# Feed-forward of a two-layer decoder trunk: the long and the short passes of a weight piece are put into another order on TensorE

## The chip, the cores and the metric

The kernel runs on one core of one Trainium2 chip. The metric is device microseconds of one execution of the whole program. Inside the core five engines run programs of their own and meet only in semaphores: TensorE (PE in the profile, with its weight loads as PEld), VectorE (DVE), ScalarE (ACT), GpSimd (POOL) and SyncE (SP), which here issues the transfers from HBM.

## The reference, cut to what matters

Two layers, each a mixer of three attentions and a feed-forward, on 256 rows of 1024 columns in float32. The change lies in the feed-forward alone:

```python
def _swiglu(x, w_gate, w_up, w_down):
    hid = jax.nn.silu(jnp.einsum('bsd,df->bsf', x, w_gate)) * jnp.einsum('bsd,df->bsf', x, w_up)
    return jnp.einsum('bsf,fd->bsd', hid, w_down)

def reference(...):
    x = _layer_norm(x, ln_in_g, ln_in_b)
    for l in range(DEPTH):          # DEPTH = 2
        mix = _mixer(x, ...)
        x = _layer_norm(DN_ALPHA * x + mix, ln1_g[l], ln1_b[l])
        ffn = _swiglu(x, w_gate[l], w_up[l], w_down[l])
        x = _layer_norm(DN_ALPHA * x + ffn, ln2_g[l], ln2_b[l])
    return x
```

`w_gate` and `w_up` are 1024 by 2816, `w_down` is 2816 by 1024.

## The kernel before

**Split numbers.** A float32 weight w is split in two: `w_hi`, a cast to the format that TensorE multiplies, and `w_lo` = w - `w_hi`. Activations are split likewise into a hi and a lo part. A product is made of three passes: hi by hi, hi by lo and lo by hi.

**Pieces of weights.** Weights arrive in pieces of at most 128 by 2048 numbers. SP starts a piece's transfer into one of three `raw` buffers (line 886), ACT casts it into `w_hi` (line 996), DVE subtracts and so fills `w_lo` (line 1147); there are five slots for `w_hi` and `w_lo`. `hi_done` and `lo_done` count finished casts and subtractions. TensorE gives a slot back through `piece_used`, or through `filled` of a bank that it finished with that piece.

**The feed-forward.** The 2816 hidden columns are done in 11 chunks c of 256. A chunk has two pieces of gate and up weights, (gu, c, 0) and (gu, c, 1), one for each half of the 1024 rows over which is summed, and one piece of down weights. Chunks 2 to 10, nine in each layer, are "turned": the weights are the stationary operand, so the hidden values come out with the hidden columns on the partitions. A turned chunk has two blocks j, 128 hidden columns each, and each block two parts, gate and up. Block 0 gathers its sums in banks 4 and 5, block 1 in banks 6 and 7, always the same banks from chunk to chunk.

For one piece and one block there are two passes of 8 matmuls each. The **long** pass multiplies `w_hi` with hi and lo activations side by side, 512 columns (line 1474). The **short** pass multiplies `w_lo` with the hi activations, 256 columns (line 1477). Below, L0 and S0 are the long and the short pass of block 0, L1 and S1 those of block 1.

When a block's banks are complete (`filled`), DVE adds the two column halves of each bank with a reduction (line 1265, which also reports the bank as `drained`), ACT applies silu (line 1115), DVE multiplies gate by up (line 1270), ACT casts the result to its hi part (line 1117) and DVE subtracts for the lo part (line 1273, which counts `hid_lo_done`). In the plan these steps are called `hidden_turned`. The down product of a chunk (lines 1433 to 1454, seen as line 1448) waits for `hid_lo_done`.

**Order.** A program written out in Python (`write_plan`) makes one list of steps; each engine walks through that list and issues its own part, so every engine's order is fixed. `prepare(i)` puts casts and subtractions of coming pieces into the list. Within a layer the down product of chunk c - 1 stands behind chunk c, for c up to 8. Behind chunk 9 there is none: chunk 10 follows at once, and then come the down products of chunks 8, 9 and 10 for the first 128 rows (t = 0), then for the other 128 (t = 1). Meanwhile the layer norm of the first 128 rows runs on DVE and ACT (`statistics`, line 1288, and `scale`, line 1376), and TensorE turns the new x of these rows (`turn_x`, line 1491) before the last down product of t = 1:

```python
            for c in range(FFN_CHUNKS - HELD, FFN_CHUNKS):
                ...
                if c == last and t == TT - 1 and layer < DEPTH - 1:
                    turn_x(0, 0)
                down(c, t, t == TT - 1)
```

A block's first long pass overwrites its banks, so before it TensorE waits until both have been drained by the last user (`take`).

Of the kernel before, what the change touches and what calls it, by code (L numbers as in the profile page):

```python
# [28 lines left out]
D_MODEL, SEQ, DEPTH = 1024, 256, 2  # L29
# [9 lines left out]
TT = SEQ // P  # L39
# [25 lines left out]
ACT_SLOTS = [[0, 1, 2, 3], [4, 5, 6, 7]]  # L65
# [71 lines left out]
def write_plan(orders, base):  # L137

    plan = []
    count = Counts()  # L140
# [35 lines left out]
    freed = [0]  # L176
# [16 lines left out]
    def finish_lo():  # L193

        if half_split:
            plan.append(("lo", half_split.pop(), (1,)))


    release = {}
    attending = [False]  # L200
# [11 lines left out]
    def prepare(i):  # L212

        if half_split and half_split[0] <= i:
            finish_lo()
        while lo_waiting and lo_waiting[0] <= i:
            split_lo()
        if attending[0]:
            start_lo()
        elif ahead[0]:  # L220
            split_lo()
        if not hi_held[0] and not weigh_next[0]():
            free_hi()
# [45 lines left out]
    turned = {}  # L269
# [28 lines left out]
    for layer, order in enumerate(orders):  # L298
# [185 lines left out]
        for c in range(2, len(QKV)):  # L484
# [3 lines left out]
            use = [dense_bank() if c > 3 else bank(2 * (c % 2) + t) for t in range(TT)]  # L488
# [69 lines left out]
        hid = {}  # L558
# [9 lines left out]
                hid[c, t] = use  # L568
                plan.append(("hidden", c, t, use, count.next("hid")))

        def gate_up_turned(c, j, half, use):
            i = at[("gu", c, half)]
            prepare(i)
            plan.append(("mm_turned", i, j, half, use, [turned[t, half] for t in range(TT)]))
            if j:
                release[i] = ("filled", use[1]) if half else ("used", count.next("used"))
                freed[0] += 1
            if half:
                plan.append(("hidden_turned", c, j, use, count.next("hid"), count.next("hid_turned")))
                for t in range(TT):  # L580
                    turned["h", c, t] = ("hid_lo_done", count.n["hid_turned"])

# [15 lines left out]
        for t in range(TT):  # L598
            for c in range(2):
                use = gu_bank()  # L600
# [11 lines left out]
        last = FFN_CHUNKS - 1  # L612
        for c in range(2, FFN_CHUNKS):
            use = [[bank(4 + 2 * j + part) for part in range(2)] for j in range(2)]
            for half in range(2):
                for j in range(2):
                    attending[0] = c == last - 1 and half == 1
                    gate_up_turned(c, j, half, use[j])
                    if (c, half, j) == (last, 1, 1):
                        plan.append(("root_table",))  # L620
                    finish_lo()
            attending[0] = False
            if c < FFN_CHUNKS - HELD + 1:
                for t in range(TT):
                    down(c - 1, t, t == TT - 1)
# [27 lines left out]
def trunk(nc, d):  # L653
# [9 lines left out]
    with ExitStack() as ctx:  # L663
# [6 lines left out]
        bank = [ctx.enter_context(nc.psum_tensor(f"bank{b}", [P, 512], F32)) for b in range(8)]  # L670
# [6 lines left out]
        act_parts = sb("act_parts", [P, KT, 2, SEQ], F32R)  # L677
        hi = {"act": act_parts[:, :, 0, :], "y": sb("y_hi", [P, 6, SEQ], F32R)}
# [85 lines left out]
        filled = [sem(f"filled{b}") for b in range(8)]  # L764
        drained = [sem(f"drained{b}") for b in range(8)]
        hi_done = sem("hi_done")
# [52 lines left out]
        def wait_lo(engine, i):  # L819

            engine.wait_ge(lo_done, 2 * (i + 1))
# [560 lines left out]
        def _(pe):  # L1382
# [9 lines left out]
            for step in PLAN:  # L1392
                kind = step[0]
                if kind == "warm":
                    for _ in range(step[1]):
                        pe.matmul(bank[1][:, 0:SEQ], logf_hi[:, 0, :], logf_lo[:, :, :].rearrange("p t n -> p (t n)"),
                                  start=True, stop=True)
                elif kind == "spread_rows":
                    pe.wait_ge(rows_hi_done, 1)
                    pe.wait_ge(rows_lo_done, 1)  # L1400
                    for a, uses in enumerate(step[1]):
                        for j, use in enumerate(uses):
                            out, done = take(use)
                            r = 2 * a + j
                            for p, part in enumerate((rows_hi, rows_lo)):
                                ins = pe.matmul(out[:, :], row_pick[:, r:r + 1].broadcast_to([P, P]), part,
                                                start=p == 0, stop=p == 1)
                            ins.then_inc(done, 1)
                    pe.wait_ge(ident_loaded, 16)
                elif kind == "turn_rows":  # L1410
                    _, t, k0, nk, use = step
# [4 lines left out]
                    out, done = take(use)  # L1416
                    for k in range(nk):
                        ins = pe.transpose(out[:, k * P:(k + 1) * P], source("x", 0, k0 + k, t), ident)  # L1418
                    ins.then_inc(done, 1)
                elif kind == "first_mm":  # L1420
                    _, t, q, use, rows = step
# [3 lines left out]
                    for k in range(2):  # L1425
                        at_k = 2 * q + k
                        pe.wait_ge(drained[rows[k][0]], rows[k][1])
                        ins = pe.matmul(bank[use[0]][:, :], merged[t][:, at_k * P:(at_k + 1) * P],  # L1428
                                        first_raw[q][:, k, :], start=at_k == 0, stop=at_k == KT - 1)
                    if q == QUARTERS - 1:  # L1430
                        ins.then_inc(filled[use[0]], 1)
                if kind == "mm":
                    _, i, t, (lhs, slots), outs, frees, (lb, ln), full = step
                    _, nk, cols = pieces[i]
# [3 lines left out]
                    wh = weights(w_hi, i, HI_SLOTS).rearrange("p (k n) -> p k n", k=nk)  # L1438
                    wl = weights(w_lo, i, HI_SLOTS).rearrange("p (k n) -> p k n", k=nk)
# [3 lines left out]
                    for o, (use, c0, width, start, stop) in enumerate(outs):  # L1443
                        for k, at_k in enumerate(slots):
                            xh = hi[lhs][:, at_k, t * P:(t + 1) * P]
                            xl = lo[lhs][:, at_k, t * P:(t + 1) * P]
                            for p, (a, w) in enumerate(((xh, wh), (xh, wl), (xl, wh))):
                                ins = pe.matmul(bank[use[0]][:, 0:width], a, w[:, k, c0:c0 + width],  # L1448
                                                start=start and k == 0 and p == 0,
                                                stop=stop and k == nk - 1 and p == 2)  # L1450
# [2 lines left out]
                    if frees:  # L1453
                        ins.then_inc(piece_used, 1)
                elif kind == "mm_turned":
                    _, i, j, half, use, ready = step
                    for b, n in ready:
                        pe.wait_ge(drained[b], n)
                    wait_lo(pe, i)
                    wh = weights(w_hi, i, HI_SLOTS).rearrange("p (k n) -> p k n", k=4)  # L1460
                    wl = weights(w_lo, i, HI_SLOTS).rearrange("p (k n) -> p k n", k=4)
                    if half == 0:
                        for part in range(2):
                            take(use[part])
                    blocks = [(part, k, slice(part * 256 + j * P, part * 256 + (j + 1) * P))
                              for part in range(2) for k in range(4)]
                    lengths = (False, True) if half and j == 0 else (True, False)
                    for long in lengths:
                        begins = half == 0 and long
                        ends = half == 1 and long == lengths[1]  # L1470
                        for part, k, cols in blocks:
                            out, at_k = bank[use[part][0]], ACT_SLOTS[half][k]
                            if long:
                                ins = pe.matmul(out[:, :], wh[:, k, cols], act_parts[:, at_k, :, :],  # L1474
                                                start=begins and k == 0, stop=ends and k == 3)
                            else:
                                ins = pe.matmul(out[:, 0:SEQ], wl[:, k, cols], hi["act"][:, at_k, :],  # L1477
                                                start=begins and k == 0, stop=ends and k == 3)
                            if ends and k == 3:
                                ins.then_inc(filled[use[part][0]], 1)  # L1480
                    if j and not half:
                        ins.then_inc(piece_used, 1)
                elif kind == "turn":
                    _, src, buf, k0, nk, t, dst, dk, use, (what, r), idx = step
# [4 lines left out]
                    out, done = take(use)  # L1489
# [3 lines left out]
                elif kind == "turn_qk":  # L1493
# [5 lines left out]
                    out, done = take(ev["bank"])  # L1499
# [4 lines left out]
                elif kind == "forget_sum":  # L1504

                    _, layer, use = step
# [130 lines left out]
```

## Time and profile before

| what | value |
|---|---|
| median of 3 runs | 829.08 us (828.97 to 829.12) |
| the profiled execution, its own time | 829.22 us |
| its span, first to last instruction | 827.4 us |
| TensorE busy | 816.9 us, 99% of the span |
| VectorE busy | 536.0 us, 65% |
| ScalarE busy | 445.1 us, 54% |
| the hardware DMA queue, share of 16 engines | 54.4% |
| mean granted TensorE clock | 0.998 |

The busy shares say which engine has the least room over the whole program. Ends of matmuls are modelled and each matmul's row overlaps the next one's start, so a share of 99% doesn't say that a matmul couldn't be faster. In the chain of work that ended last, every piece begins where the one before it ended.

### The profile page before, as it was taken

How to read it: one execution, taken by the hardware profiler on the slowest of the kernel's cores; microseconds unless marked ns; L12 is line 12 of the kernel's file. 1: busy time of each engine (PE TensorE's matmuls, PEld its weight loads, DVE VectorE, ACT ScalarE, POOL GpSimd, SP SyncE). 2: the span in 40 equal slices, each digit the busy share in tenths (PEclk: the TensorE clock that was granted, in tenths of full speed). 3: DMA queues.
4: the chain of work that ended last, by engine and by line, in shares of the span. 5: the costliest groups of instructions: out<-in, count | busy, mean ns of one | idle time of the engine just before them, and what ended most of it. 6: DMA issues, size and time to landing. Idle time of an engine off the chain costs nothing.

```text
span 827.4 us, 11236 instructions
## 1 busy us (share of the span) xinstructions
PE 816.9 (99%) x4302; PEld 683.0 (83%) x4302; DVE 536.0 (65%) x783; ACT 445.1 (54%) x639; POOL 50.6 (6%) x91
## 2 busy tenths in 40 slices
PE   8999999999999999999999999999999999999996
PEld 5888888888888888888889788878888888888885
DVE  8665656475776767566767656564686767576764
ACT  4667767645455344434448677666454544434431
POOL 0022230000000000000000414100000000000000
PEclk9999999999999999999999999999999999999999
DMA  8854444566458565654437543437754675656511
GB/s 297 287 179 141 140 140 129 180 230 218 135 155 312 195 200 160 223 181 154 152 114 246 180 152 107 148 103 251 238 195 143 212 255 160 225 176 197 166 45 51
DMA packets 93501, 148.34 MB, mean 179 GB/s; under 512 B 3460, under 2 KB 54916, under 8 KB 93448
## 3 DMA queue, kind: packets, MB, share of 16 engines
q1 hardware_dynamic: 93296, 147.54, 54.4%
q8 instruction: 35, 0.57, 0.3%
q14 instruction: 18, 0.15, 0.0%
q10 hardware_dynamic: 152, 0.07, 0.0%
HBM read 146.56 MB, written 1.05 MB: 178 GB/s over the span
## 4 chain that ended last, share of the span: by engine, by line
PE 96%; DVE 2%; ACT 1%; issue 0%; DMA 0%; DVEq 0%
PE bank L1448 63%; PE bank L1474 16%; PE bank L1477 8%; PE bank L1428 2%; PE bank L1582 1%; PE bank L1491 1%; PE bank L1572 1%; PE bank L1560 1%; PE bank L1536 1%; PE bank L1501 1%; DVE w_lo L1147 1%; ACT prob_t_squares L1100 0%; DMA prob_t_squares<-in_norms 0%; DVE x L1376 0%; PE bank L1418 0%
## 5 line engine op out<-in xcount | busy, mean ns | idle before, releaser
L1147 DVE TENSOR_TENSOR w_lo<-raw,w_hi 128x2048 fp32r<-128x2048 f32 (+5 forms) x182 | 310.4, 1715 | 95.7 <-ACT w_hi L996 95.5
L1448 PE MATMUL bank<-w_hi,act_parts 128*128 128x512 f32 (+2 forms) x1120 | 349.8, 384 | 0.0
L996 ACT CAST w_hi<-raw 128x2048 fp32r<-128x2048 f32 (+3 forms) x140 | 253.9, 1814 | 101.3 <-PE bank L1477 57.9
L1448 PEld LDWEIGHTS bank<-w_hi,act_parts 128*128 128x128 f32 x1120 | 207.6, 188 | 38.4 <-issue 1.7
L1448 PE MATMUL bank<-w_lo,act_parts 128*128 128x512 f32 (+2 forms) x560 | 211.4, 378 | 0.0
L1474 PE MATMUL bank<-act_parts,w_hi 128*128 128x512 f32 x576 | 140.4, 391 | 0.0
L1474 PEld LDWEIGHTS bank<-act_parts,w_hi 128*128 128x128 f32 x576 | 105.7, 188 | 20.4
L1448 PEld LDWEIGHTS bank<-w_lo,act_parts 128*128 128x128 f32 x560 | 105.4, 188 | 16.9 <-issue 0.2
L1448 PE MATMUL bank<-w_hi,y_hi 128*128 128x512 f32 x240 | 94.9, 395 | 0.0
L1448 PE MATMUL bank<-w_lo,y_hi 128*128 128x512 f32 x240 | 93.6, 390 | 0.0
L1448 PE MATMUL bank<-w_hi,y_lo 128*128 128x512 f32 x240 | 93.5, 390 | 0.0
L1265 DVE TENSOR_REDUCE act_fns<-bank 128x256 f32<-128x512 f32 x72 | 48.0, 687 | 51.0 <-PE bank L1474 50.8
L1477 PEld LDWEIGHTS bank<-act_parts,w_lo 128*128 128x128 f32 x576 | 76.2, 191 | 4.2
L1477 PE MATMUL bank<-act_parts,w_lo 128*128 128x256 f32 x576 | 77.5, 282 | 0.0
L1448 PEld LDWEIGHTS bank<-w_hi,y_lo 128*128 128x128 f32 x240 | 45.1, 188 | 9.6
L1115 ACT ACTIVATE act_fns<-act_fns 128x256 f32<-128x256 f32 x36 | 15.1, 420 | 70.2 <-DVE act_fns L1265 70.2
L1448 PEld LDWEIGHTS bank<-w_hi,y_hi 128*128 128x128 f32 x240 | 45.1, 188 | 9.2 <-issue 0.3
L1448 PEld LDWEIGHTS bank<-w_lo,y_hi 128*128 128x128 f32 x240 | 45.2, 188 | 8.4
L1055 ACT ACTIVATE shared<-shared,neg_max 128x128 f32<-128x128 f32 (+3 forms) x64 | 33.8, 531 | 18.9 <-DVE neg_max L1216 13.8
L1074 ACT ACTIVATE shared<-shared,rdenom 128x128 f32<-128x128 f32 (+1 forms) x64 | 25.7, 449 | 27.8 <-DVE rdenom L1236 27.7
L941 POOL TENSOR_TENSOR rope_cos<-stages,tables 128x128 f32<-128x128 f32 (+1 forms) x16 | 10.8, 674 | 429.2 <-ACT stages L1019 429.1
L1162 DVE TENSOR_TENSOR qk_parts<-bank,qk_parts 128x512 fp32r<-128x512 f32 (+1 forms) x24 | 14.4, 601 | 31.1 <-ACT qk_parts L1025 31.1
(137 smaller groups left out, 556.2 us busy)
## 6 DMA issues: line engine op xcount, KB each, us to landing
raw<-in_w_in SPq DMA_DIRECT2D x42, 1024.0 KB, 5.3
raw<-in_w_gate SPq DMA_DIRECT2D x44, 512.0 KB, 4.1
raw<-in_w_up SPq DMA_DIRECT2D x44, 512.0 KB, 5.2
raw<-in_w_down SPq DMA_DIRECT2D x22, 1024.0 KB, 5.0
raw<-in_w_o SPq DMA_DIRECT2D x8, 1024.0 KB, 5.2
raw<-in_w_in SPq DMA_DIRECT2D x8, 768.0 KB, 4.6
raw<-in_w_pa SPq DMA_DIRECT2D x4, 768.0 KB, 4.4
raw<-in_w_pc SPq DMA_DIRECT2D x4, 768.0 KB, 4.4
```

What stands on the lines that cost most here:

```text
L941: link(pool.tensor_tensor(rc, v, c4, ALU.mult))
L996: act.copy(weights(w_hi, i, HI_SLOTS), weights(raw, i, RAW_SLOTS)).then_inc(hi_done, 1)
L1055: act.activation(pr, pr, ACT.Exp, bias=neg_max[:, slot:slot + 1], scale=-1.0, accum_out=denom[:, slot:slot + 1]).then_inc(exp_done, 1)
L1074: ins = act.activation(pr, pr, ACT.Identity, scale=rdenom[:, slot:slot + 1])
L1115: act.activation(a[:, 0:256], a[:, 0:256], ACT.Silu).then_inc(silu_done, 1)
L1147: dve.tensor_tensor(weights(w_lo, i, HI_SLOTS)[:, cols], weights(raw, i, RAW_SLOTS)[:, cols], weights(w_hi, i, HI_SLOTS)[:, cols].bitcast( ...
L1162: dve.tensor_tensor(qk_lo[ev["g"] % 2][:, pairs, cols], group_view(bank[b], ev["np"], P), qk_hi[ev["g"] % 2][:, pairs, cols].bitcast(F32), ...
L1265: dve.tensor_reduce(a[:, part * SEQ:(part + 1) * SEQ], bank[b][:, :].rearrange("p (h n) -> p n h", h=2), mybir.AxisListType.X, ALU.add).th ...
L1428: ins = pe.matmul(bank[use[0]][:, :], merged[t][:, at_k * P:(at_k + 1) * P], first_raw[q][:, k, :], start=at_k == 0, stop=at_k == KT - 1)
L1448: ins = pe.matmul(bank[use[0]][:, 0:width], a, w[:, k, c0:c0 + width], start=start and k == 0 and p == 0, stop=stop and k == nk - 1 and p ...
L1474: ins = pe.matmul(out[:, :], wh[:, k, cols], act_parts[:, at_k, :, :], start=begins and k == 0, stop=ends and k == 3)
L1477: ins = pe.matmul(out[:, 0:SEQ], wl[:, k, cols], hi["act"][:, at_k, :], start=begins and k == 0, stop=ends and k == 3)
```

## The change

In each piece of gate and up weights the passes of the two blocks are put together. In the first piece both long passes come first and then both short ones: L0 L1 S0 S1, where before it was L0 S0 L1 S1. In the second piece both short passes come first, then both long ones: S0 S1 L0 L1, where before it was S0 L0 L1 S1. One step of the plan is now one pass instead of two. A long pass waits for `hi_done` of its piece alone; before, `lo_done` was waited for ahead of both passes. Block 0's `hidden_turned` still stands behind L0 in the plan, block 1's behind the last pass of block 1.

```diff
-        def gate_up_turned(c, j, half, use):
+        def gate_up_turned(c, half, use):
+
             i = at[("gu", c, half)]
-            prepare(i)
-            plan.append(("mm_turned", i, j, half, use, [turned[t, half] for t in range(TT)]))
-            if j:
-                release[i] = ("filled", use[1]) if half else ("used", count.next("used"))
-                freed[0] += 1
+            for n, long in enumerate((not half, bool(half))):
+                for j in range(2):
+                    if j == n:
+                        prepare(i)
+                    plan.append(("mm_turned", i, j, half, use[j], long, [turned[t, half] for t in range(TT)]))
+                    if half and long:
+                        plan.append(("hidden_turned", c, j, use[j], count.next("hid"), count.next("hid_turned")))
+            release[i] = ("filled", use[1][1]) if half else ("used", count.next("used"))
+            freed[0] += 1
             if half:
-                plan.append(("hidden_turned", c, j, use, count.next("hid"), count.next("hid_turned")))
                 for t in range(TT):
                     turned["h", c, t] = ("hid_lo_done", count.n["hid_turned"])
...
             for half in range(2):
-                for j in range(2):
-                    attending[0] = c == last - 1 and half == 1
-                    gate_up_turned(c, j, half, use[j])
-                    if (c, half, j) == (last, 1, 1):
-                        plan.append(("root_table",))
-                    finish_lo()
+                attending[0] = c == last - 1 and half == 1
+                gate_up_turned(c, half, [use[j] for j in range(2)])
+                if (c, half) == (last, 1):
+                    plan.append(("root_table",))
+                finish_lo()
...
                 elif kind == "mm_turned":
-                    _, i, j, half, use, ready = step
+                    _, i, j, half, use, long, ready = step
                     for b, n in ready:
                         pe.wait_ge(drained[b], n)
-                    wait_lo(pe, i)
+                    if long:
+                        pe.wait_ge(hi_done, i + 1)
+                    else:
+                        wait_lo(pe, i)
                     wh = weights(w_hi, i, HI_SLOTS).rearrange("p (k n) -> p k n", k=4)
                     wl = weights(w_lo, i, HI_SLOTS).rearrange("p (k n) -> p k n", k=4)
-                    if half == 0:
+                    if half == 0 and long:
                         for part in range(2):
                             take(use[part])
                     blocks = [(part, k, slice(part * 256 + j * P, part * 256 + (j + 1) * P))
                               for part in range(2) for k in range(4)]
-                    lengths = (False, True) if half and j == 0 else (True, False)
-                    for long in lengths:
-                        begins = half == 0 and long
-                        ends = half == 1 and long == lengths[1]
-                        for part, k, cols in blocks:
-                            out, at_k = bank[use[part][0]], ACT_SLOTS[half][k]
...
+                    for part, k, cols in blocks:
+                        out, at_k = bank[use[part][0]], ACT_SLOTS[half][k]
+                        if long:
+                            ins = pe.matmul(out[:, :], wh[:, k, cols], act_parts[:, at_k, :, :],
+                                            start=half == 0 and k == 0, stop=half == 1 and k == 3)
+                            if half and k == 3:
                                 ins.then_inc(filled[use[part][0]], 1)
-                    if j and not half:
+                        else:
+                            ins = pe.matmul(out[:, 0:SEQ], wl[:, k, cols], hi["act"][:, at_k, :],
+                                            start=False, stop=False)
+                    if j and not half and not long:
                         ins.then_inc(piece_used, 1)
```

TensorE's program is the only one that moves; those of DVE, ACT, POOL and SP have the same instructions in the same order, three lines further down in the file on DVE, ACT and SP where code stands behind the edit. On TensorE, this is the second piece of chunk 9 and the first piece of chunk 10 in layer 0, before (a row with waits is the first matmul of a step):

```order
L1477 MATMUL bank<-act_parts,w_lo 128x256 [waits lo_done,drained7,drained6]
L1477 MATMUL bank<-act_parts,w_lo 128x256 x7
L1474 MATMUL bank<-act_parts,w_hi 128x512 x8
L1474 MATMUL bank<-act_parts,w_hi 128x512 [waits lo_done,drained7,drained6]
L1474 MATMUL bank<-act_parts,w_hi 128x512 x7
L1477 MATMUL bank<-act_parts,w_lo 128x256 x8
L1474 MATMUL bank<-act_parts,w_hi 128x512 [waits drained4,lo_done,drained5,drained7]
L1474 MATMUL bank<-act_parts,w_hi 128x512 x7
L1477 MATMUL bank<-act_parts,w_lo 128x256 x8
L1474 MATMUL bank<-act_parts,w_hi 128x512 [waits drained6,lo_done,drained7]
L1474 MATMUL bank<-act_parts,w_hi 128x512 x7
L1477 MATMUL bank<-act_parts,w_lo 128x256 x8
```

The same place now, from S1 of chunk 9's second piece to S0 of chunk 10's first (long matmuls are line 1476, short ones line 1481):

```order
L1481 MATMUL bank<-act_parts,w_lo 128x256 [waits lo_done,drained7,drained6]
L1481 MATMUL bank<-act_parts,w_lo 128x256 x7
L1476 MATMUL bank<-act_parts,w_hi 128x512 [waits hi_done,drained7,drained6]
L1476 MATMUL bank<-act_parts,w_hi 128x512 x7
L1476 MATMUL bank<-act_parts,w_hi 128x512 [waits hi_done,drained7,drained6]
L1476 MATMUL bank<-act_parts,w_hi 128x512 x7
L1476 MATMUL bank<-act_parts,w_hi 128x512 [waits drained4,hi_done,drained5,drained7]
L1476 MATMUL bank<-act_parts,w_hi 128x512 x7
L1476 MATMUL bank<-act_parts,w_hi 128x512 [waits drained6,hi_done,drained7]
L1476 MATMUL bank<-act_parts,w_hi 128x512 x7
L1481 MATMUL bank<-act_parts,w_lo 128x256 [waits lo_done,drained7]
L1481 MATMUL bank<-act_parts,w_lo 128x256 x7
```

Between the end of chunk 9's L1, which fills banks 6 and 7, and chunk 10's L1, which takes them again, there are now 8 long matmuls; before, there were 8 short (S1), 8 long and 8 short. The row that waits for `drained6` and `drained7` is the place.

DVE's program at chunk 9 stays as it was (the wait of each row is on what it consumes); a subtraction of 1024 columns stands between the two blocks:

```order
L1265 TENSOR_REDUCE act_fns<-bank 128x256 [waits filled4]
L1265 TENSOR_REDUCE act_fns<-bank 128x256 [waits filled5]
L1270 TENSOR_TENSOR act_fns<-act_fns 128x256 [waits silu_done,drained5]
L1273 TENSOR_TENSOR y_lo<-act_fns,y_hi 128x256 [waits hid_hi_done]
L1147 TENSOR_TENSOR w_lo<-raw,w_hi 128x1024 [waits hi_done]
L1265 TENSOR_REDUCE act_fns<-bank 128x256 [waits filled6]
L1265 TENSOR_REDUCE act_fns<-bank 128x256 [waits filled7]
```

Nothing moved here, but the instruction that sets `filled5` now stands 8 short matmuls later on TensorE.

## Rows read from the trace of the kernel before

**Rows 1.** The page, busy time: engine, us, share of span, instructions.
```profile
PE 816.9 (99%) x4302; PEld 683.0 (83%) x4302; DVE 536.0 (65%) x783; ACT 445.1 (54%) x639; POOL 50.6 (6%) x91
```

**Rows 2.** All waits: who waited for whom, us in total, times, longest.
```profile
ACT w_hi L996 <- PE bank L1477: 57.9, 17, 3.6
...
PE bank L1491 <- DVE x L1376: 0.4, 1, 0.4
```

**Rows 3.** Chain of waits in order of time, layer 0, chunks 5 and 6.
```profile
316.67 3.65 PE bank L1474 x16
320.33 0.95 PE bank L1477 x8
321.28 5.47 PE bank L1448 x24
326.75 1.81 PE bank L1474 x8
328.56 0.95 PE bank L1477 x8
329.51 1.84 PE bank L1474 x8
331.35 1.91 PE bank L1477 x16
```

**Rows 4.** One chunk's stretch: length, then PE, PEld, DVE, ACT, POOL busy, clock, DMA.
```profile
316.67:333.27 16.60, 16.60 (x90) 14.35 (x89) 10.98 (x11) 7.30 (x8) 0.00 (x0) 1.00 0.61 190
```

**Rows 5.** Timeline of DVE, chunk 8 of layer 0: start, us, [idle before it].
```profile
372.50 1.28 DVE L1265 TENSOR_REDUCE act_fns<-bank 128x256 f32<-128x512 f32 x2
...
376.60 4.49 DVE L1147 TENSOR_TENSOR w_lo<-raw,w_hi 128x2048 fp32r<-128x2048 f32 x2 [1.46 <-ACT w_hi L996]
384.01 0.69 DVE L1265 TENSOR_REDUCE act_fns<-bank 128x256 f32<-128x512 f32 x1 [2.92 <-PE bank L1474]
```

**Rows 6.** Chain of waits, chunks 9 and 10 of layer 0, pieces on TensorE.
```profile
383.05 3.65 PE bank L1474 x16
...
387.65 1.84 PE bank L1474 x8
...
394.20 1.85 PE bank L1474 x8
```

**Rows 7.** Timeline of DVE between chunks 9 and 10 of layer 0.
```profile
384.93 0.69 DVE L1265 TENSOR_REDUCE act_fns<-bank 128x256 f32<-128x512 f32 x1 [0.22 <-PE bank L1474]
...
386.89 1.22 DVE L1147 TENSOR_TENSOR w_lo<-raw,w_hi 128x1024 fp32r<-128x1024 f32 x1
388.03 1.28 DVE L1265 TENSOR_REDUCE act_fns<-bank 128x256 f32<-128x512 f32 x2
```

**Rows 8.** Chain of waits from the end of layer 0 into layer 1.
```profile
396.08 0.70 DVE act_fns L1265
...
398.05 2.28 DVE w_lo L1147
...
403.98 1.92 ACT w_hi L996
...
411.98 0.76 DVE x L1376
...
412.79 0.66 PE bank L1491 x4
...
416.20 0.44 PE bank L1491 x4
```

**Rows 9.** Timeline of DVE: lo part of chunk 10's hidden values, layer 0.
```profile
402.47 0.43 DVE L1273 TENSOR_TENSOR y_lo<-act_fns,y_hi 128x256 fp32r<-128x256 f32 x1 [0.47 <-ACT y_hi L1117]
```

**Rows 10.** Layer 1: DVE between chunks 9 and 10, hidden end, chain's down products.
```profile
793.20 1.28 DVE L1265 TENSOR_REDUCE act_fns<-bank 128x256 f32<-128x512 f32 x2
...
805.76 0.43 DVE L1273 TENSOR_TENSOR y_lo<-act_fns,y_hi 128x256 fp32r<-128x256 f32 x1 [0.47 <-ACT y_hi L1117]
...
803.97 16.36 PE bank L1448 x72
```

More of the change, by code:

```diff
@@ L1466, in _ @@
                               for part in range(2) for k in range(4)]
-                    lengths = (False, True) if half and j == 0 else (True, False)
-                    for long in lengths:
-                        begins = half == 0 and long
-                        ends = half == 1 and long == lengths[1]
-                        for part, k, cols in blocks:
-                            out, at_k = bank[use[part][0]], ACT_SLOTS[half][k]
[L1473 to L1479, printed above, removed]
+                    for part, k, cols in blocks:
[4 more added lines that the diff above has]
+                            if half and k == 3:
                                 ins.then_inc(filled[use[part][0]], 1)
-                    if j and not half:
+                        else:
+                            ins = pe.matmul(out[:, 0:SEQ], wl[:, k, cols], hi["act"][:, at_k, :],
+                                            start=False, stop=False)
+                    if j and not half and not long:
                         ins.then_inc(piece_used, 1)
```

## The prediction, written before the changed kernel had run

> **What bounds the kernel now.** I read the busy shares first: TensorE is busy 99% of the span, the next engine 65% [rows 1]. Then the waits by engine: from the first microseconds on, all that TensorE waits for another engine in 827 us is 0.4 us, once, where it turns the new x at the end of layer 0 [rows 2]. Then one chunk's stretch: TensorE 16.60 of 16.60 us, DVE 10.98, ACT 7.30, clock 1.00 [rows 4]. So the time is TensorE's instruction stream plus its stalls, and the reader should ask two things: does the new order make the stream shorter, and does it make a stall. Two places are tight although the shares don't show it: between chunks 9 and 10, where no down product stands between two uses of the same banks [rows 6, 7], and the layer's end, where the chain of waits leaves TensorE at chunk 10's first reduction and comes back only at the turn of x [rows 8].
>
> **The stream.** The same 32 long and 32 short matmuls stay in each chunk; only neighbours change. A block of 8 long takes 1.81 us after long matmuls (326.75) and 1.84 after short ones (329.51); 16 long after a short take 3.65 = 1.84 + 1.81 [rows 3]. So a change from short to long costs 0.03 us. The down product's 24 matmuls take 5.47 behind S1 [rows 3]; 72 take 16.36 [rows 10], so 24 more cost (16.36 - 5.47) / 2 = 5.445, and the change cost 0.025 there. From long to short there is no price: 8 short take 0.95 behind long ones, 16 take 1.91 [rows 3]. Before, a chunk goes from short to long three times (S0 to L1, S0 to L0, S1 to what follows); now once (S1 to L0). Saved: 0.055 a chunk, 18 chunks, **-0.99 us**. The bounds are 0 (the 0.03 belongs to something else) and twice that.
> By the Trainium skill, page "TensorE: Matmul & The Clock Gate", section "Back-to-back issue gap", the distance between matmuls of a warm array depends on the columns alone, 216 ns for 512; the order would then be free. The rows show 1.81 / 8 = 226 ns and a dependence on the neighbour, so I keep the rows' price; by the page this term would be 0 and the sum 0.99 us higher.
>
> **More waits in the queue.** A turned chunk has 8 steps with waits where it had 4, 72 more in all. A satisfied wait costs nothing that shows: the 16 short of 331.35 have a step's border in the middle and take 1.91, twice 0.955; the 16 long of 316.67 have one too [rows 3]. Price 0. That long passes no longer wait for `lo_done` is worth 0 too: TensorE never waited for it [rows 2].
>
> **Block 0 completes later.** In the second piece S1 now stands ahead of L0, so banks 4 and 5 fill 0.955 us later, and block 0's reductions on DVE with all that is queued behind. Block 1 still completes at the piece's end. In the ordinary chunks slack covers this. In chunk 8 the reductions of banks 6 and 7 end at 373.78 [rows 5], then at 374.74; the next chunk's L1 will ask for them when its L0 ends, at 383.05 - 1.91 - 1.84 - 0.95 = 378.35 [rows 6, 3]. The two subtractions end at 381.09, then 382.05, and DVE sits idle until the next reduction for 2.92 us [rows 5]. ACT's casts there wait for TensorE's slots [rows 2]; SP's transfers hang on the same subtractions and start at most 0.96 later, for pieces used a chunk afterwards. Price 0; without the cover it would be up to 0.96 a chunk.
>
> **The new stall, chunk 9 to 10.** Before, L0 of chunk 9's second piece ended at 383.05 + 1.84 = 384.89 and bank 5's reduction began at 384.93 [rows 6, 7]. DVE then runs block 0's remaining steps, half a subtraction (386.89) and the reductions of banks 6 and 7, which end at 388.03 + 1.28 = 389.31 [rows 7]. Chunk 10's L1 wanted the banks at 390.45: 387.65 + 1.84 + 0.95 [rows 6, 3], 1.1 us of room. Now everything on DVE is 0.955 later: the banks are free at 390.27, seen by TensorE at about 390.32 (0.05 from x ready at 412.74 to the turn at 412.79, [rows 8]). L1 comes behind L0 alone: 387.65 + 1.81 = 389.46. So it waits 0.86, and restarting a drained pipeline costs 0.22, as the turn behind a wait takes 0.66 and the same turn without one 0.44 [rows 8]. Stall **1.06 us**, in each layer (layer 1 has the same places 405.17 later: 388.03 + 405.17 = 793.20, [rows 10]): **+2.12**. Behind the waiting L1 stands the rest of TensorE's program. Bounds: 0.86 without the restart; 1.3 with it doubled.
>
> **The end of layer 0.** From chunk 10's L0 (end 394.20 + 1.85 = 396.05) the chain runs without a gap through DVE and ACT: reductions, subtraction at 398.05, cast at 403.98, x at 411.98, the turn at 412.79 [rows 6, 8], which TensorE is already waiting for [rows 2]. So what shifts that L0 shifts the turn. Chunk 10 now, from 387.65: L0 1.81, stall 1.06, L1 1.81, four short 3.82, L0 1.84, end 398.0: 1.95 later. Of that 1.06 is the stall counted above; the rest, **+0.95 less 0.06 of changes from short to long**, is the later completion. TensorE's own savings in chunk 10 are lost in its wait at the turn, but those of chunks 2 to 9 pull the chain forward. Chunk 10's down product of t = 0 needs `hid_lo_done` at 402.47 + 0.43 + 1.95 = 404.85 [rows 9] and TensorE is through with the 24 matmuls ahead of it at 398.0 + 1.81 + 5.445 = 405.26 (weight loads a little sooner); a small miss would vanish in the wait at the turn.
>
> **Sum.** Layer 0: +1.95 at the turn, less 7 x 0.055 + 0.03 saved up to chunk 9's second piece = +1.54. Layer 1 has no such chain: TensorE's 72 down matmuls start at 803.97 and the hidden lo part is ready at 805.76 + 0.43 [rows 10], with 5.4 us until chunk 10's down product. There +1.06 - 9 x 0.055 = +0.57. Together **+2.1 us**: 829.22, the profiled execution's time, becomes 831.3; the median of the runs, 829.08, is 0.14 lower, so **831.2 us**, or +0.25%.
>
> **Rivals.**
> 1. *Savings don't come* (the page's rule above as a mechanism of this kernel: order is free). Then 1.95 + 1.03 = +2.98: 832.1. Against it: 1.81 and 1.84 repeat in every chunk. Chance 0.10.
> 2. *No stall at chunk 10* (not slower): DVE drains banks 6 and 7 in time. It decides from 0.86 us on: DVE would have to gain that much between 384.93 and 389.31, where its idle time is some half a microsecond (the same step waits 0.47 for ACT in [rows 9]) and the rest is work. Left are 0.95 - 0.99: 829.0, no change. Chance 0.08.
> 3. *The delay at the turn doesn't reach TensorE*, because something else holds the turn back: 2.12 - 0.99 = +1.1: 830.2. Against it: the turn's wait ends on DVE's x [rows 2]. Chance 0.06.
> 4. *Neither delay counts*: -0.99, 828.1, a gain below what can be told. Chance 0.04.
> My forecast has 0.72.
>
> **Range and chances.** A measurement of this kernel can tell about 0.2%, 1.66 us, from no change. The forecast's unknowns are the price of a change from short to long (0 to double: up to 1 us either way) and the restart (about 0.4 either way), together some 1.1. 830.0 to 832.4 takes these and rivals 1 and 3 in, and leaves out 2 and 4. Slower by over 0.2%: rival 1 and nine tenths of the forecast, 0.75. Within 0.2%: the rest of the forecast, rivals 2 and 3 and most of 4, 0.23. Faster: 0.02.
>
> **What would show it.** The waits of TensorE would have a new row of two waits of about 0.85 us each, on DVE's reduction; the wait at the turn grows from 0.4 to about 1.3 us (turn at 412.79 + 1.95 = 414.74, TensorE there at 398.0 + 1.81 + 60 x 0.227 = 413.4). The first reduction of bank 4's idle time grows from 2.92 to about 3.9. A chunk lasts 16.54 instead of 16.60. In chunk 10 of both layers L1 starts about a microsecond after L0's end. The prediction is wrong if the chunk's length moves by more than 0.1 us in either direction, since 18 chunks multiply it, if waits show up in the ordinary chunks, or if DVE's reductions of banks 6 and 7 end by 389.4 on the old scale.

## The result: 831.9 us, 0.33% slower

The changed kernel takes 831.9 us (median of 6 runs, 831.65 to 832.89) against 829.18 us for the kernel before (6 runs, 828.97 to 829.62): ratio 1.0033, interval 1.0023 to 1.0044. That is 2.7 us more; 2.1 had been forecast. The profiled execution took 832.89 us with a span of 831.1 us.

First, all that TensorE waits for in the changed kernel: who waited for whom, us in total, times, longest.

```profile
PE bank L1476 <- DVE act_fns L1268: 1.9, 2, 0.9
PE bank L1399 <- POOL logf_lo L922: 1.3, 1, 1.3
PE bank L1493 <- DVE x L1379: 1.3, 1, 1.3
PE bank L1409 <- DVE w_lo L1323: 0.5, 1, 0.5
```

The first row is new: two waits, one a layer, of a long pass (line 1476 now) on DVE's reduction. The third answers to the one in [rows 2], and has grown from 0.4 to 1.3 us. The second and the fourth stand in the first five microseconds of the program, and the kernel before has them too (1.3 and 0.5). No ordinary chunk has a wait.

Second, an ordinary chunk of the changed kernel: the stretch, its length, busy time of PE, PEld, DVE, ACT and POOL, clock and DMA.

```profile
305.64:322.20 16.56, 16.56 (x90) 14.36 (x89) 10.99 (x12) 7.17 (x7) 0.00 (x0) 1.00 0.59 192
```

16.56 us instead of 16.60 [rows 4]: the regrouping does make TensorE's stream shorter, by 0.04 us a chunk.

Third, the chain of waits through chunks 9 and 10 of layer 0 and on to the turn: start, us, what.

```profile
380.92 3.83 PE bank L1481 x32
384.76 1.85 PE bank L1476 x8
...
386.63 0.70 DVE act_fns L1268
...
388.69 1.13 DVE w_lo L1150
389.82 1.21 DVE act_fns L1268 x2
391.03 0.14 issue
391.17 2.06 PE bank L1476 x8
393.23 3.83 PE bank L1481 x32
397.06 1.85 PE bank L1476 x8
...
400.91 2.29 DVE w_lo L1150
...
414.83 0.76 DVE x L1379
415.59 0.04 issue
415.64 0.66 PE bank L1493 x4
```

Before, the chain stayed on TensorE through chunk 9 and most of chunk 10 and left it at chunk 10's L0 [rows 6, 8]. Now it leaves at chunk 9's L0 (end 386.61), runs through DVE's steps for block 0, half a subtraction and the reductions of banks 6 and 7, and comes back 0.14 us later with chunk 10's L1. Undisturbed, L1 would have ended at 386.61 + 3 x 1.81 = 392.04; it ended at 391.17 + 2.06 = 393.23: a stall of 1.19 us, 0.94 of it idle (from 386.61 + 2 x 1.81 = 390.23 to 391.17) and 0.25 a longer pass (2.06 against 1.81). Then the chain leaves once more at chunk 10's L0, as before. The same two passes in layer 1, chunk 9's L0 and chunk 10's L1:

```profile
791.67 1.85 PE bank L1476 x8
...
798.07 2.09 PE bank L1476 x8
```

There L1 would have ended at 793.52 + 3 x 1.81 = 798.95 and ended at 800.16: a stall of 1.21 us.

To set these terms beside the whole, the two profiles have to be compared from the first turned chunk on, since they differ at the program's start already. Timeline of TensorE, two of its first 512-column matmuls, the kernel before:

```profile
5.33 0.39 PE L1406 MATMUL bank<-w_hi 128*128 128x512 f32 x1
5.56 0.39 PE L1406 MATMUL bank<-w_lo,w_hi 128*128 128x512 f32 x1
```

and the changed kernel, same place, where the program is the same:

```profile
5.38 0.63 PE L1409 MATMUL bank<-w_hi 128*128 128x512 f32 x1
5.80 0.63 PE L1409 MATMUL bank<-w_lo,w_hi 128*128 128x512 f32 x1
```

In the one execution these matmuls start 0.23 us apart, in the other 0.42. The first long matmul of layer 0 comes 1.05 us later (260.21 and 261.26). In the kernels below, all with the same start, it lies between 0.28 us earlier and 1.26 later than before. Three of them have TensorE's program exactly as in the change and move DVE's subtraction alone, and theirs comes 0.04, 0.30 and 1.26 later; so the shift doesn't come from the order of the passes. The other end of the comparison is the last addition of the down product to x (line 1288, now 1291). In the chains of waits, before and after:

```profile
820.36 0.71 DVE x L1288 x2
```

```profile
824.01 0.71 DVE x L1291 x2
```

From the first long matmul to there it is 820.36 - 260.21 = 560.15 us before and 824.01 - 261.26 = 562.75 after: **+2.60 us** in the profiles, +2.7 in the medians. Split at the turn and at layer 1's first long matmul (665.38 and 668.17): up to the turn +1.80, from there to layer 1's chunks -0.06, from there on +0.86.

### The profile page after: what moved, and what is told of

It reads as the page before. It is cut to its first block, busy times and chain, and to the rows that moved or that the text cites. A ratio compares the mean times of both kernels' runs of the same rounds, so it can differ in the third digit from the quotient of the medians.

```text
span 831.1 us, 11308 instructions
## 1 busy us (share of the span) xinstructions
PE 818.8 (99%) x4302; PEld 684.4 (82%) x4302; DVE 535.7 (64%) x783; ACT 442.8 (53%) x639; POOL 49.7 (6%) x91
## 3 DMA queue, kind: packets, MB, share of 16 engines
HBM read 146.56 MB, written 1.05 MB: 178 GB/s over the span
## 4 chain that ended last, share of the span: by engine, by line
PE 95%; DVE 3%; ACT 1%; issue 0%; DMA 0%; DVEq 0%
PE bank L1451 62%; PE bank L1476 15%; PE bank L1481 8%; PE bank L1431 2%; PE bank L1584 1%; PE bank L1493 1%; PE bank L1574 1%; PE bank L1562 1%; PE bank L1538 1%; PE bank L1503 1%; DVE w_lo L1150 1%; DVE act_fns L1268 1%; PE bank L1409 0%; ACT prob_t_squares L1103 0%; PE bank L1421 0%
## 5 line engine op out<-in xcount | busy, mean ns | idle before, releaser
L1476 PE MATMUL bank<-act_parts,w_hi 128*128 128x512 f32 x576 | 137.1, 390 | 1.9 <-DVE act_fns L1268 1.9
L1481 PEld LDWEIGHTS bank<-act_parts,w_lo 128*128 128x128 f32 x576 | 71.5, 192 | 1.4
L1481 PE MATMUL bank<-act_parts,w_lo 128*128 128x256 f32 x576 | 71.9, 283 | 0.0
L944 POOL TENSOR_TENSOR rope_cos<-stages,tables 128x128 f32<-128x128 f32 (+1 forms) x16 | 12.9, 808 | 432.6 <-ACT stages L1022 432.6
```

Source lines behind the costliest of these rows:

```text
L944: link(pool.tensor_tensor(rc, v, c4, ALU.mult))
```

## The experiments

The theory: the loss is two stalls of chunk 10's L1 on banks 6 and 7, which DVE frees too late, and a turn delayed by block 0's later completion, less a small saving in the stream. The first rival: each part of the new order costs by itself, spread over the chunks. The second: the 72 more groups of waits cost.

All kernels are the changed one with this function, in which `alone` says where the old order is taken, and `behind` where DVE's subtraction is put behind block 1's steps (false where nothing is said):

```diff
+BLOCKS = [((0, True), (0, False), (1, True), (1, False)), ((0, False), (0, True), (1, True), (1, False))]
+LENGTHS = [((0, True), (1, True), (0, False), (1, False)), ((0, False), (1, False), (0, True), (1, True))]
...
         def gate_up_turned(c, half, use):
             i = at[("gu", c, half)]
-            for n, long in enumerate((not half, bool(half))):
-                for j in range(2):
-                    if j == n:
-                        prepare(i)
-                    plan.append(("mm_turned", i, j, half, use[j], long, [turned[t, half] for t in range(TT)]))
-                    if half and long:
-                        plan.append(("hidden_turned", c, j, use[j], count.next("hid"), count.next("hid_turned")))
+            alone = ...
+            order = (BLOCKS if alone else LENGTHS)[half]
+            for n, (j, long) in enumerate(order):
+                behind = ...
+                if n == 0 or n == (2 if alone else 3) and not behind:
+                    prepare(i)
+                ends = bool(half) and j not in [b for b, _ in order[n + 1:]]
+                plan.append(("mm_turned", i, j, half, use[j], long, ends, [turned[t, half] for t in range(TT)]))
+                if ends:
+                    plan.append(("hidden_turned", c, j, use[j], count.next("hid"), count.next("hid_turned")))
+            if behind:
+                prepare(i)
```

(`ends` marks the pass that completes a block; TensorE sets `filled` there.) Each was timed beside the kernel before, in 11 runs, in 9 with chunk 10's second piece old and in 6 with the whole subtraction. "Profile" is the stretch from the first long matmul to the last addition to x, less 560.15.

| run | medians, us: it, before | ratio and interval | profile |
|---|---|---|---|
| first piece only | 829.11, 829.06 | 1.0000, 0.9991 to 1.0009 | -0.13 |
| second piece only | 830.06, 829.06 | 1.0006, 0.9998 to 1.0015 | +0.83 |
| chunk 9's second piece old | 829.74, 829.06 | 1.0002, 0.9994 to 1.0011 | +0.60 |
| last two old | 828.40, 829.06 | 0.9989, 0.9980 to 0.9998 | -0.78 |
| waits only | 829.30, 829.11 | 1.0003, 0.9994 to 1.0011 | -0.16 |
| chunk 10's second piece old | 830.87, 829.11 | 1.0022, 1.0013 to 1.0032 | +1.47 |
| reduce first, chunk 9 | 829.77, 829.11 | 1.0005, 0.9997 to 1.0014 | +0.28 |
| whole subtraction | 836.24, 829.11 | 1.0083, 1.0069 to 1.0097 | +7.74 |
| reduce first, chunks 9 and 10 | 828.11, 829.33 | 0.9984, 0.9975 to 0.9993 | -1.30 |
| the same, chunk 10's second piece old | 828.35, 829.33 | 0.9986, 0.9977 to 0.9994 | -1.13 |

The ratio is an estimate from all runs and not the quotient of the medians (830.06 / 829.06 would be 1.0012, not 1.0006). Five of the intervals take 1 in; these five, and the three below 1, lie wholly under the 1.0023 to 1.0044 of the whole change. That of chunk 10's second piece overlaps it, so there the profile has to decide.

**The two halves of the change.** First piece only:

```diff
+            alone = half == 1
```

> Only the first piece of each chunk takes the new order (L0 L1 S0 S1), the second keeps S0 L0 L1 S1. Theory (the loss is a stall of chunk 10's L1 on banks 6 and 7, in each layer, plus a later turn at the end of layer 0, less about 0.04 us a chunk for fewer changes from short to long): one change saved per chunk, 18 x 0.02 = 0.4 us; the banks come free at the old moment, just when L1 now asks for them, so a stall of 0 to 0.4 us a layer. Against the kernel before: -0.4 to +0.4 us. Rival (grouping costs by itself, a like share in each piece): about half of the whole change's +2.7, so +1.3.

Second piece only:

```diff
+            alone = half == 0
```

> Only the second piece of each chunk takes the new order (S0 S1 L0 L1), the first keeps L0 S0 L1 S1. Theory: banks 6 and 7 come free 0.95 us later, but chunk 10's L1 asks for them 0.95 later than in the whole change, so the stall is 0 to 0.4 us a layer; the turn at the end of layer 0 is 0.95 later; 0.4 saved. Against before: +0.6 to +1.4 us, and this run and the first piece's together well under the +2.7 of the whole change, because the stall needs both parts. Rival (each part costs by itself): the two add up to +2.7.

Together they cost -0.13 + 0.83 = +0.7 us, the whole change 2.6. The parts don't add up, as the theory wanted: either alone just uses up the room at the banks, and only both exceed it by much. The first rival falls. At chunk 10's L1 both runs touch the limit, and the waits of TensorE don't list it. In the chain, the 16 long matmuls over the border of the passes in the first run, and L1 in the second:

```profile
387.62 3.87 PE bank L1479 x16
```

```profile
390.02 2.07 PE bank L1479 x8
```

Behind short matmuls 16 long ones ordinarily take 3.65 and 8 take 1.84 [rows 3]: 0.22 and 0.23 us are lost with no idle time between the rows. The profile models the ends of matmuls, and they overlap the next one's start; that may be why the view of waits lists neither so short a wait nor the restart behind a longer one.

**Two pieces of 36 put back.** Chunk 9's second piece in the old order, all else new:

```diff
+            alone = c == FFN_CHUNKS - 2 and half == 1
```

> The whole change, but the second piece of chunk 9 alone, two pieces of the program's 36, goes back to S0 L0 L1 S1. Theory: the stall of 1.2 us in each layer falls to 0 to 0.4, the later turn (0.95) stays: against before +0.2 to +1.0 us, against the whole change -1.7 to -2.5. Rival (a cost spread over the chunks): 1/18 of it comes back, so still about +2.6.

Two of 2.6 us come back with two pieces. Chunk 10 as well:

```diff
+            alone = c == FFN_CHUNKS - 1 or c == FFN_CHUNKS - 2 and half == 1
```

> The whole change, but the second piece of chunk 9 and both pieces of chunk 10 go back to the old order. Theory: no stall and no later turn; only the saved changes from short to long are left, 7 chunks x 0.04 and a little in each layer: -0.6 us against before. Rival (a cost spread over the chunks): about 8/9 x 2.7 = +2.3.

828.40 against 829.06 us: with these three pieces of a layer in the old order the change is a small gain, -0.78 in the profile where -0.6 was expected. It is the saving in the stream by itself.

**The waits alone.** Old order everywhere, each pass a step of its own:

```diff
+            alone = True
```

> The old order of the matmuls everywhere, but each pass is a step of its own with its waits, and long passes wait for the cast alone, as in the change: 72 more groups of waits, nothing else. Theory: satisfied waits cost nothing, 0.0 us against before (within 0.3). Rival (the waits in TensorE's queue are what costs): +2.7, 0.037 us for each of 72.

-0.16 us in the profile, +0.19 in the medians, ratio 1.0003: satisfied waits cost nothing that can be measured. The second rival falls.

**The turn alone.** Chunk 10's second piece in the old order:

```diff
+            alone = c == FFN_CHUNKS - 1 and half == 1
```

> The whole change, but chunk 10's second piece goes back to S0 L0 L1 S1. Theory: both stalls of 1.2 us stay, the later completion of chunk 10's block 0, 0.95 us at the turn of layer 0, is gone: +2.4 - 0.75 = +1.6 us against before, 0.95 under the whole change, all of it in layer 0. Rival (the turn does not hold TensorE up): no difference from the whole change, +2.7.

+1.47 in the profile, 1.13 under the whole change where 0.95 was expected; by the medians (+1.76 and +2.72) it is 0.96. TensorE's waits of this run on the reduction and at the turn:

```profile
PE bank L1479 <- DVE act_fns L1271: 1.9, 2, 0.9
...
PE bank L1496 <- DVE x L1382: 0.3, 1, 0.3
```

The wait at the turn is 0.3 us, near the 0.4 of [rows 2], and the two waits on the reduction still sum to 1.9.

**DVE's order.** TensorE's program untouched, one subtraction moved on DVE:

```diff
+                behind = c == FFN_CHUNKS - 2 and half == 1
```

> TensorE's program as in the change; on DVE alone, the half subtraction of chunk 9 between the two blocks moves behind block 1's steps, so that banks 6 and 7 are reduced as soon as they are full. Theory (the stall is DVE's queue): banks free about 0.9 us after they fill, before chunk 10's L1 asks (1.8 us after): no stall in either layer, the later turn stays: +0.2 us against before, 2.4 under the whole change. Rival (TensorE's order alone costs): +2.7 as before, since TensorE's program is the same.

+0.28 in the profile, +0.66 in the medians, where +0.2 was expected; the wait on the reduction is gone. DVE's timeline between chunks 9 and 10:

```profile
385.62 0.69 DVE L1274 TENSOR_REDUCE act_fns<-bank 128x256 f32<-128x512 f32 x1 [0.22 <-PE bank L1482]
...
387.58 1.28 DVE L1274 TENSOR_REDUCE act_fns<-bank 128x256 f32<-128x512 f32 x2
```

From bank 5's reduction to the end of bank 7's it is 388.86 - 385.62 = 3.24 us; in the changed kernel it was 391.03 - 386.63 = 4.40, and chunk 10's L1 asks two long passes after block 0's end, 2 x 1.81 = 3.62 us. So the late drain was DVE's queue, half a subtraction ahead of the reductions. The other direction, a whole subtraction there:

```diff
-                attending[0] = c == last - 1 and half == 1
+                attending[0] = False
```

> TensorE's program as in the change; on DVE the subtraction of chunk 9 between the two blocks is done whole (2048 columns, 2.28 us) instead of half (1.22 us). Theory: banks 6 and 7 come free 1.1 us later, each stall grows from 1.2 to 2.3 us: +4.9 us against before, with two waits of about 2.0 us on DVE's reduction. Rival (TensorE's order alone costs): +2.7.

The waits came as expected, but the time is 7.1 us above before, not 4.9. TensorE's waits of this run, then the stretches behind the first of them, from the wait's end (392.44) on:

```profile
PE bank L1479 <- DVE act_fns L1271: 4.0, 2, 2.0
```

```profile
392.40:394.40 2.00, 1.96 (x6) 1.56 (x7) 0.78 (x2) 1.61 (x2) 0.00 (x0) 0.63 0.83 271
394.40:396.40 2.00, 2.00 (x9) 1.71 (x8) 1.31 (x1) 0.59 (x1) 0.00 (x0) 0.52 0.60 232
396.40:400.00 3.60, 3.60 (x32) 3.56 (x31) 0.98 (x1) 1.90 (x1) 0.00 (x0) 1.00 0.37 95
```

The third number from the right is the granted clock: 0.63 and 0.52 for four microseconds. The stretch behind the wait of 0.94 us in the changed kernel has 1.00:

```profile
391.10:393.10 2.00, 1.94 (x9) 1.64 (x10) 1.53 (x3) 1.59 (x2) 0.00 (x0) 1.00 0.04 8
```

In the chain of the run with the whole subtraction, the passes behind its wait:

```profile
392.44 3.35 PE bank L1479 x8
395.79 4.11 PE bank L1482 x32
```

3.35 + 4.11 where the changed kernel took 2.06 + 3.83: 1.57 us, and in layer 1 3.23 + 4.24 where it took 2.09 + 3.83, 1.55 us. These 3.1 us are what the theory lacked: 4.9 + 3.1 = 8.0, near the 7.74 of the profile. The clock accounts for them: of full clock (0.37 + 0.48) x 2.00 = 1.70 us are missing in the two stretches.

The six runs differ here by their mean granted clock. The one with 0.998, no less than the changed kernel's 0.997 and 0.998, took 833.54 us, 4.43 above before and near the 4.9 expected. Two with 0.996 took 835.04 and 835.81, and three with 0.994, the profiled one among them, 836.67 to 838.22. So the excess over the theory comes and goes with the clock; that it fell at one of the two places in the runs with 0.996 is likely, but only the profile of the slowest run shows the places.

**A version that beats both.** Both subtractions, of chunks 9 and 10, behind block 1's steps:

```diff
+                behind = c >= FFN_CHUNKS - 2 and half == 1
```

> TensorE's program as in the change; on DVE alone, in chunks 9 and 10 the subtraction between the two blocks moves behind block 1's steps. Theory: no stall at chunk 10, and the chain to the turn at the end of layer 0 loses a subtraction of 2.28 us ahead of block 1's reductions, of which about 1.1 us count, so the turn is ready before TensorE comes: no wait there (0.36 us idle and 0.22 restart saved against before). With the saved changes from short to long, 18 x 0.04: -1.3 us against before, 4.0 under the whole change. Rival (TensorE's order alone costs): +2.7.

The same with chunk 10's second piece old:

```diff
+            alone = c == FFN_CHUNKS - 1 and half == 1
```

> As the run with both subtractions moved, but chunk 10's second piece in the old order S0 L0 L1 S1. Theory: block 0 of chunk 10 is 0.95 us earlier, but TensorE no longer waits at the turn either way, so nothing more is gained and the change from S1 to the down product is back: -1.2 us against before, the same as the run beside it within 0.1. If the turn still holds TensorE up there, this run is up to 0.5 us faster than that one.

-1.30 and -1.13 us in the profiles, where -1.3 and -1.2 were expected. The two were to lie within 0.1 of each other and are 0.17 apart, 0.24 in the medians, with intervals that overlap almost wholly. In both, the waits of TensorE have no row for the turn any more. The chain of the first in layer 0 stays on TensorE throughout:

```profile
391.38 3.82 PE bank L1485 x32
395.20 3.65 PE bank L1482 x16
398.85 13.60 PE bank L1457 x60
412.45 0.44 PE bank L1499 x4
```

The turn takes 0.44, not 0.66, so nothing was waited for. With TensorE's program exactly as in the change, 828.11 us: 0.16% faster than the kernel before, ratio 0.9984, where the change itself was 0.33% slower. The gain may not all need the new order: 0.58 us of it was expected from the wait at the turn (0.36 idle, 0.22 restart), which the kernel before has as well. What the moved subtractions would do for the kernel before was not run.

## Why the prediction was right, point by point

- **The new stall.** Place, cause and sign as predicted, in both layers. Forecast 1.06 us (its own terms, 0.86 and 0.22, make 1.08: a slip of 0.02), measured 1.19 and 1.21. What was small is mostly the return from DVE to TensorE: 0.14 us from the reduction's end (391.03) to the pass (391.17), where I had taken 0.05 from the turn's rows. One correction to the section on the change: its count for the kernel before, 8 short, 8 long and 8 short, begins at L1, but there it was S1 that completed banks 6 and 7, at 387.65 [rows 6]. So the room from their completion to chunk 10's L1 was 8 long and 8 short matmuls, and is now 8 long. That DVE's queue makes it is shown: without the half subtraction it is gone, with a whole one the wait doubles.
- **The end of layer 0.** +1.54 forecast at the turn, +1.80 measured. TensorE's wait there is 1.3 us as predicted. With chunk 10's second piece put back it is 0.3 us.
- **The saving in the stream.** The term that was mis-sized: 0.055 a chunk forecast, about 0.04 measured (16.60 to 16.56), so -0.7 instead of -0.99. In the changed kernel the down product takes 5.44 as I had worked out, and a block of long passes behind short ones still pays; but the 16 long matmuls behind a down product take 3.63, not 2 x 1.81, and the 32 short 3.83, not 3.82. Hundredths of a microsecond read from rounded rows were multiplied by 18. The rule by which matmul distance depends on the columns alone (the Trainium skill, page "TensorE: Matmul & The Clock Gate", section "Back-to-back issue gap", which gives it for an isolated matmul and says that weight loads count too in a stream) would have made this term 0 and the sum +3.1; the run with the last two chunks put back shows that it is not 0: -0.78 in its profile, and an interval under 1.
- **The sum.** 2.10 forecast, 2.60 in the profiles. The rest of 0.5 is 0.27 from the stream (0.015 x 18) and 0.28 from the two stalls (0.13 and 0.15), less the 0.06 between the turn and layer 1's chunks, for which the forecast has no term. The first two both made the forecast low; no large errors cancelled.
- **More waits, and cover in the ordinary chunks.** Price 0 for both, and no wait of TensorE shows up in any ordinary chunk.
- **A sign that was wrong.** I expected DVE's idle time before a block's first reduction to grow from 2.92 to about 3.9 us. It is 2.88: the subtractions ahead of it also start 0.95 us later, as my own working of the cover said, so the gap moves and doesn't widen. Of after, the row that answers to the last of [rows 5]:

```profile
385.72 0.69 DVE L1268 TENSOR_REDUCE act_fns<-bank 128x256 f32<-128x512 f32 x1 [2.88 <-PE bank L1476]
```

- **Rivals.** No stall at chunk 10, and a turn that doesn't reach TensorE, are both refuted by the waits, and with them the rival in which neither counts. Savings that don't come are refuted by the run that keeps them alone.

## What to carry to other kernels

Where the bounding engine never waits, an order can still be wrong for the engine that empties its results. Regrouping passes so that like follows like moves completion times: count, at every place where a bank is reused, the time from its completion to its next use, and set it against everything that stands in the emptying engine's queue in between, at the tightest place and not at the average one. If that is what breaks, mend the other engine's order: here it turned a loss of 2.7 us into a gain of 1.2.

## What the runs showed of the hardware

- **Behind waits of 2.0 us TensorE's clock fell in most runs, behind waits of 0.94 and 1.3 us it did not.** In the profile of the run with the whole subtraction the granted clock is 0.63 and 0.52 in the two stretches of 2.00 us behind the wait in layer 0, 0.65 and 0.50 in those of layer 1 (1 is the full 2.4 GHz, 0.5 the lower level, 1.2), and 1.57 and 1.55 us were lost on top of the waits. The stretches behind the shorter waits of the changed kernel are at 1.00. One of the six runs, at a mean clock of 0.998, didn't lose it. The Trainium skill, page "TensorE: Matmul & The Clock Gate", section "HAM oscillation — how this bites in real kernels", says that an idle TensorE falls back to the half clock and pays for it again at each gap; the trace agrees, with 0.52 and 1.57 us at the first wait. The gaps of that section's example are longer than the 2.0 us that were enough here. So the cost of the stall was not linear where the clock fell: in the profiles twice the wait cost more than three times as much, (7.74 - 0.28) / (2.60 - 0.28) = 3.2, while in the run that kept its clock it was a little under twice, (4.43 - 0.66) / (2.72 - 0.66) = 1.8 by the medians of the others.
- **The start varies from execution to execution**, with the same instructions: by 1.05 us between the two main profiles, where two of the first 512-column matmuls start 0.23 or 0.42 us apart, and by 1.54 us (259.93 to 261.47) over all twelve. The granted clock reads 1.00 there in both main profiles (4.60 to 8.10 us), so no row shows why. That spread is as large as several terms here, so profiles were compared from a later mark.
